# Other column orders for the products of nine down-projection units and six recurrence units

## The edit

`column_order` gives a view of the same columns in another order. With `(a, c)` the columns are cut into `a` equal parts, and `c` neighbouring columns are taken from each part in turn: order `(2, 4)` of 512 columns takes 0-3, 256-259, 4-7, 260-263 and so on. The moving operand's two parts and the PSUM output have the same order, so each column of the product lands where it did. Units 1 to 9 of the second down projection get one order each, and six of the eight `rows` units of the recurrence's projections (9 to 14) one each.

```diff
+OD_ORDER = (None, (2, 4), (2, 16), (2, 64), (4, 16), (8, 32), (16, 4))
+DN1_ORDER = (None, (2, 2), (2, 4), (2, 8), (2, 16), (2, 64), (4, 4), (4, 16), (16, 4), (8, 64), None)
...
+            def column_order(ap, order):
+
+                if order is None:
+                    return ap
+                return ap.rearrange("p (a b c) -> p b a c", a=order[0], c=order[1])
...
-            def rows(u, act_h, act_l, ready=None, o=None, between=None):
+            def rows(u, act_h, act_l, ready=None, o=None, between=None, order=None):
...
-                        ins = passes((G[bank(u)] if o is None else o)[:, 256 * t:256 * t + 256], (act_h[:, kt, c], act_l[:, kt, c]),
-                                     (hi[:, kt, :], lo[:, kt, :]), kt == 0, kt == KT - 1)
+                        ins = passes(column_order((G[bank(u)] if o is None else o)[:, 256 * t:256 * t + 256], order),
+                                     (act_h[:, kt, c], act_l[:, kt, c]),
+                                     (column_order(hi[:, kt, :], order), column_order(lo[:, kt, :], order)),
+                                     kt == 0, kt == KT - 1)
...
+                order = DN1_ORDER[j] if ph == "dn1" else None
+
...
-                        ins = passes(o[:], (act_h[:, first + kk, c], act_l[:, first + kk, c]),
-                                     (hi[:, kk, w], lo[:, kk, w]), j == 0 and kk == 0, j == last and kk == 1)
+                        ins = passes(column_order(o[:], order), (act_h[:, first + kk, c], act_l[:, first + kk, c]),
+                                     (column_order(hi[:, kk, w], order), column_order(lo[:, kk, w], order)),
+                                     j == 0 and kk == 0, j == last and kk == 1)
...
             for j in range(5):
-                unit(u0 + 8 + j, rows)
+                unit(u0 + 8 + j, rows, order=OD_ORDER[j])
                 level(4 + j, 0)
                 level(j, 1)
-            unit(u0 + 13, rows)
+            unit(u0 + 13, rows, order=OD_ORDER[5])
             hg_out(0)
             level(5, 1)
-            unit(u0 + 14, rows)
+            unit(u0 + 14, rows, order=OD_ORDER[6])
```

## What the kernel has to compute

```python
def swiglu(h, w1, w3, w2):
    return (jax.nn.silu(h @ w1) * (h @ w3)) @ w2      # w2: 2816 x 1024

def hgrn2_mixer(h, w_in, w_out, norm_g, lb):
    B, S, _ = h.shape
    proj = (h @ w_in).astype(jnp.float32)             # w_in: 1024 x 4096
    qp, fp, ip, gp = _split(proj, ODD_SIZES)          # four of 1024 columns
    ...
```

## Baseline

| | |
|---|---|
| median of 3 runs | 1021.79 us (1020.87 to 1022.98) |
| profiled execution, its own time | 1022.37 us |
| its span | 1019.8 us |
| TensorE matmuls, busy | 1008.9 us, 99%, 6914 instructions |
| TensorE weight loads, busy | 905.6 us, 89%, beside the matmuls |
| VectorE busy | 761.3 us, 75% |
| ScalarE busy | 539.2 us, 53% |
| granted TensorE clock over the run | 0.999 |

### Its profile

The page is one execution under the profiler, slowest core; times in us unless marked ns, Lnnn a source line. Parts: engine busy times, 40 slices in busy tenths (PEclk is TensorE's granted clock), DMA queues, the critical chain, the costliest instruction groups (busy, mean ns, idle before and its releaser), DMA issues.

```text
span 1019.8 us, 17235 instructions
## 1 busy us (share of the span) xinstructions
PE 1008.9 (99%) x6914; PEld 905.6 (89%) x6914; DVE 761.3 (75%) x1041; ACT 539.2 (53%) x757; POOL 31.8 (3%) x49
## 2 busy tenths in 40 slices
PE   8999999999999999999999999999999999999997
PEld 7999899898888889998888888889999988888885
DVE  6888587698887457897788888447788869888632
ACT  6876485574544346865464544336534365454431
POOL 1100000000000001000000000001000100000000
PEclk9999999999999999999999999999999999999999
DMA  9833554266555546443345555555434237555521
GB/s 342 349 135 134 197 198 152 86 226 209 205 185 188 204 165 269 176 157 126 125 165 206 203 177 197 206 181 208 166 130 166 84 129 248 201 197 178 201 83 42
DMA packets 27293, 183.41 MB, mean 180 GB/s; under 512 B 3200, under 2 KB 3472, under 8 KB 6112
## 3 DMA queue, kind: packets, MB, share of 16 engines
q1 hardware_dynamic: 25056, 175.01, 48.0%
q0 software_dynamic: 1744, 7.16, 1.9%
q10 hardware_dynamic: 432, 0.37, 0.1%
HBM read 181.48 MB, written 1.05 MB: 179 GB/s over the span
## 4 chain that ended last, share of the span: by engine, by line
PE 99%; ACT 1%; DVE 0%; issue 0%; ACTq 0%
PE GT L1918 11%; PE D L1918 11%; PE GT L1881 10%; PE GT L1882 9%; PE GT L1883 9%; PE D L1881 8%; PE D L1883 8%; PE D L1882 8%; PE GT L1924 6%; PE D L1924 5%; PE D L2652 1%; PE GT L2088 1%; PE GT L2146 1%; PE D L2510 1%; PE GT L2525 1%; PE GT L2107 1%
## 5 line engine op out<-in xcount | busy, mean ns | idle before, releaser
L1033 DVE TENSOR_TENSOR s_wlo<-s_raw,s_whi 128x2048 fp32r<-128x2048 f32 (+1 forms) x164 | 355.5, 2170 | 97.4 <-ACT s_whi L516 95.8
L516 ACT ACTIVATE s_whi<-s_raw 128x2048 fp32r<-128x2048 f32 (+1 forms) x164 | 298.0, 1820 | 140.5 <-PE D L1883 86.1
L1918 PE MATMUL GT<-s_x,s_whi 128*128 128x512 f32 x512 | 124.4, 390 | 0.0
L1918 PE MATMUL D<-s_x,s_whi 128*128 128x512 f32 x480 | 116.4, 390 | 0.0
L1918 PEld LDWEIGHTS GT<-s_x,s_whi 128*128 128x128 f32 x512 | 93.6, 188 | 17.3
L1881 PE MATMUL D<-s_whi,s_hTh 128*128 128x512 f32 x264 | 103.0, 390 | 0.0
L1883 PE MATMUL D<-s_whi,s_hTl 128*128 128x512 f32 x264 | 102.7, 389 | 0.0
L1882 PE MATMUL D<-s_wlo,s_hTh 128*128 128x512 f32 x264 | 102.7, 389 | 0.0
L1918 PEld LDWEIGHTS D<-s_x,s_whi 128*128 128x128 f32 x480 | 87.8, 188 | 16.3
L1881 PE MATMUL GT<-s_x,s_whi 128*128 128x256 f32 x336 | 94.6, 282 | 0.0
L1883 PE MATMUL GT<-s_x,s_wlo 128*128 128x256 f32 x336 | 93.4, 278 | 0.0
(11 more groups left out here) (409 smaller groups left out, 1788.6 us busy)
## 6 DMA issues: line engine op xcount, KB each, us to landing
s_raw<-in_stream SPq DMA_DIRECT2D x164, 1024.0 KB, 4.8
s_gb<-in_rows POOLq DMA_DIRECT2D x4, 512.0 KB, 4.1
s_xn<-in_x SPq DMA_DIRECT2D x2, 512.0 KB, 4.6
s_raw<-in_stream SPq DMA_DIRECT2D x4, 256.0 KB, 6.6
s_y<-in_mem POOLq DMA_DIRECT2D x1, 1024.0 KB, 10.2
s_w<-in_cmpw POOLq DMA_DIRECT2D x1, 1024.0 KB, 10.9
s_poolm<-in_poolm POOLq DMA_DIRECT2D x1, 768.0 KB, 12.1
s_retd<-in_retm POOLq DMA_DIRECT2D x1, 768.0 KB, 5.2
```

The source lines that it names most:

```text
L516: nc.scalar.activation(high(u, n), raw[:, u % RING, 0:n], ACT.Copy)\
L1033: nc.vector.tensor_tensor(low(u, n), raw[:, u % RING, 0:n], high(u, n), ALU.subtract)\
L1918: return nc.tensor.matmul(o[:, f, :], high_block(u, kt, f), x2[:, kt, :], start=start, stop=stop)
```

## On the chip

Slower: a run takes 0.62% more time than it did.

The changed kernel takes 1028.52 us, the median of 3 runs (1027.57 to 1028.65), where the kernel before took 1021.79: 6.73 us slower, a ratio of 1.0062 with a 95% interval of 1.0044 to 1.008.

What follows compares the result with a forecast made beforehand. TensorE was taken to bound the kernel from end to end. No terms were summed to the forecast 1022.3 us (range 1018.0 to 1032.0): it lay near no change, between a 4.8 us gain (1017.0) and a 7.4 us loss (1029.2).

Steps and rivals of the forecast that it cites:

- likeliest case: Reordered matmuls: the lost sixteenth belongs to the stream whatever its order, so the kernel stays; chance 0.45 for within 0.2%.
- what bounds the kernel, and what is exposed: TensorE holds 99% of the last-ending chain; reordered down-projection matmuls (49.0 us) and recurrence projections (32.6 us) are exposed, 81.6 us.
- the slower way: Reordered matmuls: a cycle lost at every break of a run, 7.4 us, for 1029.2 us; chance 0.41 for slower.
- the rival's terms: Extra cycles per wide matmul in runs of 2, 4, 8: 224, 96, 32; per narrow in runs of 4: 48; 17,664 altogether.
- the sixteenth: Loss in both matmul shapes, 13.3 ns per wide and 6.7 per narrow; an order losing nothing would gain 4.8 us (1017.0).
- the evidence from the recurrence's own products: Queries read in runs as short as one element: 32 of 32 columns took 1.12 us, 32 unbroken of 64 columns 1.15.
- the side that was suspected: PSUM writes: unbroken in the recurrence's own products; the skill says non-contiguous access slows matmuls significantly, no row shows it; unsized.

## Looking back

### Why the prediction was right in its range and wrong in its likeliest case

**The main cause.** The kernel became slower because TensorE's moving operand is read from SBUF in short broken runs, which slows the stream of columns itself. With the reads alone reordered the kernel took 1028.27 us, and with the PSUM writes alone reordered 1021.08, beside 1020.98 of the kernel before. The whole change took 1028.52 us, 6.73 over the 1021.79 before it. One unit, in runs of 2 columns, went from 5.44 to 8.14 us and holds 2.70 us of it. Work beside the matmuls is not the cause: in a unit in runs of 2 from 16 parts four matmuls took 1.95 us with the DMA engines busy for 84% of the time, and 1.95 us with VectorE, ScalarE and the DMA idle.

**Right: what bounds the kernel, and what is exposed.** The prediction said that TensorE is the path from end to end and that each nanosecond on one of the 504 changed matmuls goes into the end. The units' own lengths grew by 5.65 us in the down projection and 1.23 us in the recurrence, and the span by 6.1 us after a start of that stage that happened to be 0.75 us earlier. No other engine took up or gave back any of it.

**Right by a sum whose terms were off: the slower way.** The prediction named as the strongest way to slower a cycle lost at every break, beyond one in 16 columns: 7.4 us, 1029.2 us. Measured were 6.88 us in the units, and 1028.52 us; the range held it because it reached up to this rival, not by the 1022.3 us that was forecast. But the rival's terms miss in both directions. The wide unit (512 columns to a matmul) in runs of 2 loses 112.5 ns per matmul more than before (339.2 - 226.7), not 93.3; the three in runs of 4 lose 20 to 41, not 40; the two in runs of 16, priced at nothing, lose 13.3 and 5.8. Of the narrow units (256 columns to a matmul) the two in runs of 4, priced at 0.96 us each, lose 0.62 and 0.03 us, and the two in runs of 16, priced at nothing, 0.28 and 0.29. With other orders in the same units, runs of 2 taken from 4 to 64 parts cost 216 to 254 ns per wide matmul more, with no more breaks. So a cycle a break is not the law; the sum came near by luck, because the misses cancelled.

**Wrong: the likeliest case, no change.** From the same 0.4427 ns per column in both shapes, a sixteenth over the 0.4167 of 2.4 GHz, the prediction concluded that the sixteenth likely belongs to the stream whatever its order, and that the kernel then stays where it is. The premise says nothing on broken orders: both shapes and both tiles had been read unbroken. A loss that is common to unbroken streams is a floor for them, not a price for others. No order of the change went clearly under that floor: the best wide unit took 5.46 us where 5.44 was the rate of before.

**Wrong: the evidence from the recurrence's own products.** The prediction took 32 matmuls of 32 columns in runs of one element, 1.12 us, against 32 unbroken ones of 64 columns, 1.15 us, as a sign that broken reads are free. These rows could not show it: half the columns took almost the same time, 35 and 36 ns each, so it was not the columns that set their pace. At the 0.4427 ns a column of the reordered units 32 of them would need 14 ns, and even twice that hides in 35. A row that is to price a stream must come from work that the stream bounds.

**Wrong: the side that was suspected.** The prediction remarked that the writes of the recurrence's own products are unbroken. That left the PSUM side as the open risk, and the page of the Trainium skill that it cited points there too. With the output alone in fifteen broken orders every wide unit stood at 226.7 ns per matmul. The Trainium skill ("PSUM — Partial Sum Buffer", Specifications) says that any non-contiguous access pattern slows matmuls significantly; for these fp32 outputs in runs of 2 to 64 columns the measurement decides against it. The Trainium skill ("SBUF — State Buffer", Door 1: The DMA port swizzle) gives SBUF lines of 16 bytes, with full bandwidth from two hits on a line. The trace agrees that runs shorter than 16 bytes are the dear ones, but a run of 2 fp32 columns makes just two hits, and it took 1.5 times (339.2 ns) to 2.1 times (11.54 us for 24) the unbroken pace, so on the two hits the measurement decides against it as well.

**What stays open.** The runs show that the broken reads cost, not by what mechanism. Runs of 4 to 32 columns cost between nothing and 51 ns per wide matmul (6.67 us for 24 with order (8, 4)), and neither the number of breaks nor the length of the jumps puts the costs in order. The jump does seem to matter: runs of 4 that jump 16, 32 and 64 columns lost 0, 20 and 51 ns per wide matmul and 1, 12 and 23 per narrow one, of half the columns; but at 128 columns the two part (41 and 13 ns), so this is a hint and not a rule. Nor is it known why one unit with order (16, 8) ran at 220 ns in one kernel and at 230.8 in another, on another chip, where it was preceded by another order.

### What to carry to other kernels

Where TensorE is the bound, keep the moving operand's inner run long: runs of 64 fp32 columns cost nothing here in any unit (1021.48 us against 1020.98), runs of 8 to 32 up to 8% of the matmul (5.90 us for a unit of 5.45), and runs of 2 made it 1.5 to 2.1 times as long. If a product needs its columns in another order, put the order on the PSUM output, which was free down to runs of 2, and not on the operand's read. And price a stream only by rows that the stream bounds: check that their time follows the number of columns.

### What the runs showed of the hardware that was not expected

- A permuted PSUM output costs nothing: 226.7 ns per 512 columns with every order tried (runs of 2 to 64 columns), 1021.08 us against 1020.98.
- A moving operand in runs of 2 columns is dearer from many parts than from two: 339 ns per matmul from 2 parts, 442 to 481 from 4, 16 and 64 (10.62, 11.54 and 11.04 us for 24).
- The sixteenth that both unbroken shapes lose is not a hard floor. In one unit 22 matmuls in a row stood at 220.0 ns, 528 cycles of 2.4 GHz for 512 columns instead of 544. The TensorE timeline of the kernel with fifteen other orders, where that unit begins (start, duration, instruction):

```profile
694.08 0.40 PE L1885 MATMUL D<-s_whi,s_hTh 128*128 128x512 f32 x1
694.31 0.39 PE L1886 MATMUL D<-s_wlo,s_hTh 128*128 128x512 f32 x1
694.54 0.38 PE L1887 MATMUL D<-s_whi,s_hTl 128*128 128x512 f32 x1
694.76 0.38 PE L1885 MATMUL D<-s_whi,s_hTh 128*128 128x512 f32 x1
694.98 0.38 PE L1886 MATMUL D<-s_wlo,s_hTh 128*128 128x512 f32 x1
```

The distance falls from 0.23 to 0.22 us within the unit, at the third matmul, and stays there until its end. With that order in all nine wide units it did not appear once (5.53 to 5.54 us each, 230.6 ns per matmul), so nothing can be built on it yet.
